# SSD output inside the first expert stage, and attention's norm and projections in one stage

## The diff under test

The SSD output stage goes away; its work is placed in the expert stage of layer 0. Its weights take the place of the query weights, y takes ring slots 2 to 7, z slots 0 and 1. The first three heads' query weights go into the slots of tiles 0 to 2 once these are turned, the rest is loaded after the last product. Turned y goes through PSUM banks 3 and 4, the product through 5 and 6. The residual and the sum go through `total`. The norm stage goes away too; the attention projection loads x, norms four tiles, starts its projections, and turns the two context tiles between them. The opening and SSD projection stages only get other places for some buffers. Removed `ssd_output_stage` and `norm_stage` are seen in the kernel before.

```diff
 def peer_stage(...):
+        if ssd is not None:
+            wq = ssd[:, 0:PH * KD * 2 * P]
+            ring = ssd[:, PH * KD * 2 * P:].rearrange("p (s c) -> p s c", s=SLOTS)
+            so_w = wq.rearrange("p (m c) -> p m c", m=MX)
+            y = ring[:, 2:SLOTS, :]
...
+            yT = [sb("so_yT", [P, MX, P])[:], rows[:, 1].rearrange("p s c -> p (s c)").rearrange("p (m c) -> p m c", m=MX)]
...
         @block.sync
+            if ssd is not None:
+                load_z(0)
+                sp.dma_start(ng[:], ins["ssd_norm_g"]).then_inc(ng_in, 16)
+                for q_ in range(4):
+                    sp.dma_start(so_w[:, 4 * q_:4 * q_ + 4, :], ...).then_inc(so_in[q_], 16)
+                    if q_ == 0:
+                        load_z(1)
+                load_residual(0)
+                load_gate(0)
             sp.dma_start(gain[:], ...)
             load_mods(0)
...             # keys, iota
+            elif ssd is not None:
+                load_z(2)                 # waits: tile 0 gated
+                load_first_head(0)        # waits: tile 0 turned; ring slot 2
+                load_residual(1)
+                load_z(3)
+                load_first_head(1)
+                load_first_head(2)
+                load_z(4)
+                load_z(5)
+                for t in range(1, NT - 1):
+                    store_row(t)
+                    sp.wait_ge(y_stored, 16 * t)
+                    load_residual(t + 1)
+                    if t == LAT - 1:
+                        load_gate(1)
+                sp.wait_ge(y_full, NT)
+                for head in (3, 4, 5, 6, 7, 0, 1, 2):
+                    load_wq(head)
+                load_x(1)
...
         @block.gpsimd
+                if ssd is not None:
+                    if n == 0:
+                        pool.wait_ge(y_gated, NT)
+                    if 2 <= n < 5:
+                        pool.wait_ge(projected, n - 1)
+                    if n == 5:
+                        pool.wait_ge(y_turned, 4 * NT)
...
         @block.tensor
+            def turn_y(t):
+                pe.wait_ge(y_gated, t + 1)
+                for q_ in range(4):
+                    n = 4 * t + q_
+                    if n >= 2:
+                        pe.wait_ge(y_copied, n - 1)
+                    for m in range(4):
+                        at = (4 * q_ + m) * P
+                        mm = nc.tensor.transpose(k.ps[:, 3 + n % 2, m * P:(m + 1) * P], y[:, t, at:at + P], k.ident[:])
+                    mm.then_inc(y_turned, 1)
+            def mix_y(t):
+                if t >= 1:
+                    pe.wait_ge(y_read, t)
+                pe.wait_ge(y_copied, 4 * (t + 1))
...             # 32 products into banks 5 and 6
+            if ssd is not None:
+                turn_y(0)
+                turn_y(1)
+                mix_y(0)
+                turn_y(2)
+                mix_y(1)
             for half in range(2):
                 turn_h(0, half)
+            if ssd is not None:
+                turn_y(3)
+                mix_y(2)
+                project(0)
+                turn_y(4)
+                turn(0)
+                score(0)
+                mix_y(3)
+                turn_y(5)
+                project(1)
+                turn(1)
+                score(1)
+                mix_y(4)
+                project(2)
+                turn(2)
+                score(2)
+                mix_y(5)
...
         @block.vector
+            def copy_yT(t):
...
+                dve.wait_ge(y_squared, t + 1)
+                for q_ in range(4):
+                    n = 4 * t + q_
+                    dve.wait_ge(y_turned, n + 1)
+                    V.tensor_tensor(yT[t % 2][:, 4 * q_:4 * q_ + 4, :], k.ps[:, 3 + n % 2, :]..., ALU.mult).then_inc(y_copied, 1)
...
+                gate_y(0)
+                gate_y(1)
+                copy_yT(0)
+                gate_y(2)
+                copy_yT(1)
             scale_gain(0)
+                add_y(0)
             mean(0)
             invert_root(0)
             scale_h(0)
             shift_h(0)
+                copy_yT(2)
+                gate_y(3)
+                add_y(1)
+                copy_yT(3)
+                gate_y(4)
+                add_y(2)
+                copy_yT(4)
+                gate_y(5)
             for u in range(2):
                 for level in range(LEVELS):
                     rank(u, level)
+                if ssd is not None and u == 0:
+                    add_y(3)
+                    copy_yT(5)
+                if ssd is not None and u == 1:
+                    add_y(4)
+                    add_y(5)

 def attention_project_stage(...):
+        parts = ((0, LAT), (LAT, NT))
...             # sync: x 0 to 3, gain, modulation, first weights; x 4 and 5, their modulation; the rest
         @block.tensor
+            for t in range(LAT):
+                turn(t)
+            pe.wait_ge(copied, LAT)
             pe.wait_ge(small_in, 32)
             for m in range(NM + 1):
+                if m in (2, 4):
+                    turn(LAT + m // 2 - 1)
+                if m == AH:
+                    pe.wait_ge(copied, NT)
...
         @block.vector
+            find_scales(0)       # after the squares of four tiles
+            for t in range(LAT):
+                norm(t)
+            find_scales(1)
+            for t in range(LAT, NT):
+                norm(t)
```

More of the change, by code:

```diff
@@ L95, in load_modulation_weights @@
         sp.wait_ge(free, value)
-    sp.dma_start(w[:, slot, :], k.ins["ada_w"][g]).then_inc(w_in, 16)
+    sp.dma_start(w[slot], k.ins["ada_w"][g]).then_inc(w_in, 16)
     sp.dma_start(b[:, slot, :], k.ins["ada_b"][:, g * BANK:(g + 1) * BANK]).then_inc(b_in, 16)
@@ L107, in modulate_on_pe @@
                 at = kt * BANK + j * P
-                mm = nc.tensor.matmul(out, k.cs[:, kt, :], w[:, slot, at:at + P], start=kt == 0, stop=False)
+                mm = nc.tensor.matmul(out, k.cs[:, kt, :], w[slot][:, at:at + P], start=kt == 0, stop=False)
             else:
@@ L227, in _ @@
                 V.tensor_tensor(x[:, t, :], x[:, t, :], sh[:, r, :], ALU.add).then_inc(h_ready, 1)
[L230 to L330, removed]
@@ L970, in peer_stage @@
-def peer_stage(k, layer, tiles, src, dst, final, held=None, residual=None):
+def peer_stage(k, layer, tiles, src, dst, final, held=None, residual=None, ssd=None):
     nc, ins = k.nc, k.ins
@@ L994, in peer_stage @@
         EARLY = 5 if held is not None else SLOTS
+        if ssd is not None:
[3 more added lines that the diff above has]
+            y = ring[:, 2:SLOTS, :]
+            rows = sb("pe_rows", [P, 2, 2, D])
+            x, h = rows[:, :, 0, :], rows[:, :, 1, :]
+            yT = [sb("so_yT", [P, MX, P])[:], rows[:, 1].rearrange("p s c -> p (s c)").rearrange("p (m c) -> p m c", m=MX)]
+            ng = sb("so_ng", [P, MX])
+            yss, ysd, yrs = sb("so_ss", [P, NT]), sb("so_sd", [P, NT]), sb("so_rs", [P, NT])
+            so_in, ng_in, z_in = [k.sem(f"so_w_in{q_}") for q_ in range(4)], k.sem("so_ng_in"), [k.sem(f"so_z_in{s_}") for s_ in range(2)]
+            gate_in, res_in, head_in = k.sem("so_gate_in"), k.sem("so_res_in"), [k.sem(f"so_head_in{head}") for head in range(3)]
+            y_gated, y_squared, y_mean, y_root, y_inv = k.sem("so_gated"), k.sem("so_squared"), k.sem("so_mean"), k.sem("so_root"), k.sem("so_inv")
+            y_turned, y_copied, y_full = k.sem("so_turned"), k.sem("so_copied"), k.sem("so_full")
+            y_read, y_added, y_stored = k.sem("so_read"), k.sem("so_added"), k.sem("so_stored")
         if held is not None:
@@ L1013, in peer_stage @@
         diag = sb("pe_diag", [P, NDIAG, P])
[L1014 removed]
+        total, g2 = sb("pe_total", [P, D]), sb("pe_g2", [P, D])
+        if ssd is None:
+            x = sb("pe_x", [P, 2, D])
         if final:
@@ L1125, in project @@
                 t, head = u // PH, u % PH
-                if u < PH:
+                if ssd is not None and u < 3:
+                    pe.wait_ge(head_in[u], 16)
+                elif ssd is not None and u < 3 + PH:
+                    pe.wait_ge(wq_in[head], 16)
+                elif u < PH:
                     pe.wait_ge(wq_in[head], 16)
@@ L1133, in project @@
                     at = head * (KD * 2 * P) + kt * 2 * P
-                    mm = nc.tensor.matmul(k.ps[:, 0, 0:2 * P], hT[:, t % 2, kt, :], wq[:, at:at + 2 * P],
+                    moving = ring[:, 2 + u, kt * 2 * P:(kt + 1) * 2 * P] if ssd is not None and u < 3 else wq[:, at:at + 2 * P]
+                    mm = nc.tensor.matmul(k.ps[:, 0, 0:2 * P], hT[:, t % 2, kt, :], moving,
                                           start=kt == 0, stop=kt == KD - 1)
@@ L1163, in add_expert @@
                     pe.wait_ge(o_read, LAT)
+                if first == 0 and t == 1 and ssd is not None:
+                    pe.wait_ge(y_read, NT)
                 pe.wait_ge(diag_ready, n + 1)
@@ L1201, in mix_out @@
                 mm.then_inc(o_full, 1)
+            def turn_y(t):
```

(200 more changed lines are left out.)

178 lines of the change are left out of this document (41 added, 137 removed).

## The program it belongs to

```python
# end of the SSD mixer
y_out = rmsnorm(y * jax.nn.silu(z), norm_g) @ out_w          # 2048 -> 1024
x = x + g1 * y_out
# the expert mixer
h = modulate(x, norm_ffn_g[i], sh2, sc2)
q = (h @ w_q).reshape(bsz, length, PEER_HEADS, 2, PEER_DKEY // 2)
s = jnp.einsum('blhcd,hcnd->blhcn', q, sub_keys)
s_top, i_top = lax.top_k(s, PEER_TOPK)
...
best_s, best_pos = lax.top_k(cand_s, PEER_TOPK)
act = jax.nn.gelu(jnp.einsum('btd,bted->bte', hb, u_tab[ib]))
out = jnp.einsum('bte,bted->btd', gb * act, v_tab[ib])
x = x + g2 * out
# attention, layer 1
h = modulate(x, norm_mix_g[1], sh1, sc1)
q, k, v = jnp.split(h @ qkv_w, [DA_QK_DIM, 2 * DA_QK_DIM], axis=-1)   # then rope on q and k
```

## Where the time went without the edit

| | |
|---|---|
| time, median of 3 | 4911.37 us (4910.77 to 4919.15) |
| profiled execution | 4919.25 us, its span 4917.3 us |
| TensorE, VectorE, ScalarE, GpSimd busy | 87%, 58%, 38%, 32% of the span |
| SSD output stage | first load issued at 861.03 us, last VectorE instruction at 1053.81 us |
| experts of layer 0 | first load issued at 1058.65 us, last store issued at 3060.23 us |
| norm | first load issued at 3064.12 us |
| attention projection | first load issued at 3099.18 us |

### Profiler output for the unedited kernel

How to read it: one execution, slowest core, us unless ns; L and a number is a source line. 1 busy time by engine, 2 the same in 40 slices (tenths; PEclk the granted TensorE clock), 3 DMA queues, 4 the chain that set the end, 5 groups by cost and what they waited for, 6 DMA issues and landing times. The chain is left out here.

```text
span 4917.3 us, 44145 instructions
## 1 busy us (share of the span) xinstructions
PE 4257.0 (87%) x13470; PEld 2086.9 (42%) x13470; DVE 2835.7 (58%) x6686; ACT 1871.4 (38%) x5303; POOL 1595.8 (32%) x1414
## 2 busy tenths in 40 slices
PE   6999799978888888888888886899888888888887
PEld 4665366433433333333333332455543333333332
DVE  3330299226666666666666664215656666666665
ACT  2110265014444444444444443104434444444443
POOL 0000176004444444434344442000034444444443
PEclk8999999989999999999999999899999999999999
DMA  5542000449999999999999998210289999999998
GB/s 215 194 159 96 24 1 1 163 157 420 420 420 419 419 415 414 418 413 416 417 408 419 412 414 356 91 43 2 107 334 421 421 415 421 419 413 420 417 420 353
DMA packets 218108, 1512.88 MB, mean 308 GB/s; under 512 B 25400, under 2 KB 26360, under 8 KB 47248
## 3 DMA queue, kind: packets, MB, share of 16 engines
q0 software_dynamic: 184320, 1342.26, 66.1%
q1 hardware_dynamic: 33552, 167.81, 8.9%
HBM read 1494.15 MB, written 15.83 MB: 307 GB/s over the span
## 5 line engine op out<-in xcount | busy, mean ns | idle before, releaser
L1166 PE MATMUL ps<-pe_ring,pe_diag 128*128 128x512 f32 x3072 | 1497.6, 624 | 289.5 <-ACT pe_diag L1267 284.5
L1435 DVE CUSTOM_DVE_ANT_0 pe_ring<-pe_ring,pe_h 128x1024 f32<-128x1024 f32 x768 | 941.3, 1226 | 648.9 <-DMA pe_ring<-in_peer_uv,pe_ids 648.7
L1119 POOL DMA_INDIRECT pe_ring<-in_peer_uv,pe_ids x768 | 829.6, 1080 | 1357.5 <-PE ps L1166 1058.3
L1166 PE MATMUL ps<-held,pe_diag 128*128 128x512 f32 x2048 | 995.4, 623 | 188.4 <-ACT pe_diag L1267 186.4
L1166 PEld LDWEIGHTS ps<-pe_ring,pe_diag 128*128 128x128 f32 x3072 | 558.2, 195 | 1135.4 <-ACT pe_diag L1267 638.9
L1119 POOL DMA_INDIRECT held<-in_peer_uv,pe_ids x512 | 558.5, 1091 | 1290.4 <-PE ps L1166 692.7
L1259 ACT ACTIVATE pe_act<-pe_dot 128x1 f32<-128x1 f32 x1280 | 259.5, 203 | 1706.1 <-DVE pe_dot L1435 1704.1
L1435 DVE CUSTOM_DVE_ANT_0 held<-held,pe_h 128x1024 f32<-128x1024 f32 x512 | 627.6, 1226 | 425.6 <-DMA held<-in_peer_uv,pe_ids 425.6
L1166 PEld LDWEIGHTS ps<-held,pe_diag 128*128 128x128 f32 x2048 | 372.5, 195 | 751.0 <-ACT pe_diag L1267 415.2
L1267 ACT ACTIVATE pe_diag<-ident,pe_weight 128x128 f32<-128x128 f32 x1280 | 513.8, 401 | 42.0
L1263 ACT ACTIVATE pe_weight<-pe_act,pe_gates 128x1 f32<-128x1 f32 x1280 | 377.0, 295 | 46.4
(11 more groups left out here) (227 smaller groups left out, 4183.4 us busy)
## 6 DMA issues: line engine op xcount, KB each, us to landing
ip_wz<-in_ada_w SPq DMA_DIRECT2D x20, 2048.0 KB, 8.2
y<-in_w_xbc SPq DMA_DIRECT2D x24, 512.0 KB, 5.0
pe_ring<-in_peer_uv,pe_ids POOLq DMA_INDIRECT x768, 15.4
ada_w<-in_ada_w SPq DMA_DIRECT2D x4, 2048.0 KB, 13.6
ip_wz<-in_w_z SPq DMA_DIRECT2D x4, 2048.0 KB, 7.8
so_w<-in_ssd_out_w SPq DMA_DIRECT2D x4, 2048.0 KB, 18.5
pe_wq<-in_peer_q_w SPq DMA_DIRECT2D x8, 1024.0 KB, 19.2
ap_w<-in_w_qk SPq DMA_DIRECT2D x16, 512.0 KB, 3.5
```

Of the source, the lines that this page charges most:

```text
L1119: pool.indirect_dma_start(out=ring[:, n % SLOTS, :], out_offset=None, in_=ins[f"peer_uv{layer}"], in_offset=bass.IndirectOffsetOnAxis(ap=i ...
L1166: mm = nc.tensor.matmul(k.ps[:, 3 + 2 * (t % 2) + b, :], diag[:, n % NDIAG, :], ring[:, n % SLOTS, D + b * BANK:D + (b + 1) * BANK], start ...
L1435: V.tensor_tensor_reduce(out=ring[:, n % SLOTS, 0:D], in0=ring[:, n % SLOTS, 0:D], in1=h[:, t % 2, :], scale=1.0, scalar=0.0, op0=ALU.mult ...
```

## Timing with the edit

New time over old: 1.0018, so close to no change.

| | before | changed |
|---|---|---|
| time, median of 9 runs each | 4912.35 us (4910.18 to 4923.27) | 4929.16 us (4919.4 to 4930.96) |
| ratio | | 1.0018, 95% interval 1.0009 to 1.0026 |
| profiled execution, its span | 4919.25, 4917.3 us | 4920.0, 4918.2 us |
| the two groups of times | 4910.2 to 4912.4 (5 runs), 4919.2 to 4923.3 (4) | 4919.4 to 4921.9 (4), 4929.2 to 4931.0 (5) |

What follows compares the result with a forecast made beforehand. TensorE's products, then the query and ranking chain to the first gather, then full DMA engines to the expert stage's end were taken as the bound. 4911 + 26 - 7 = 4930; predicted 4929 us, range 4904 to 4948.

Steps and rivals of the forecast that it cites:

- The wait for the third z tile and the two banks: Layer 0's expert stage: second tile's last transposes wait for VectorE's copy behind tile 2's gating; first product near 905, +26 us.
- The 2 to 3 us at the lower clock after the idle: First product in layer 0's expert stage: TensorE's lower clock after its idle adds 2 to 3 us.
- The third tile's transposes behind the norm, +9: Layer 0's expert stage: the third tile's transposes wait for the first tile's whole norm, +9 us.
- the later seams, +8: Between later products in layer 0's expert stage: the later seams cost some 3 us each, +8 us.
- queries and the turning of h, 19: Among layer 0's products: three queries with their scores, and the turning of h, put in 19 us.
- The first slot free near 266 us after the first load: Layer 0's gather ring: slot 0 is released only after the last product (near 1117), near 1127.
- The query weights left over, about 12 us: After slot 0's release: 8 MB of late query weights share the full DMA; about 12 us of them remain.
- Sum of this part, +26: Layer 0's gather stream: the ninth gather is worth 1139 against 1113 before, +26 us.
- Attention, -7: Attention's start: a stage boundary, rope wait and two norms leave; about 10 saved, 4 given back, -7 us with smaller waits.
- the pace of the gathers, taken as given: Layer 0's gathers to the expert stage's end: DMA engines are full, so any shift moves the end one for one.
- The way to the other side: Tile 2's z lands early, first product near 880; stage end moves -1 to -5, time 4901 us; chance of faster 0.13.

## Looking back

### Why the prediction was right and where it was wrong

**The main cause of the outcome.** The kernel got 9 to 10 us slower within either group of times. Moving the SSD output into the expert stage delayed the stream of gathers by 26.7 us (at the 17th of VectorE's 768 dots, counted from the first load of the output work), and 23 of them are one wait: the second tile's transposes have two PSUM banks, so the last two of them wait for VectorE's copy, and VectorE stands before that copy in the gating of the third tile, whose z had not landed. With VectorE's copy ahead of that gating, and nothing else changed, the first product started 23.2 us after the stage's first load in place of 44.2, the 65th dot came 23.0 us earlier, and the kernel took 4898.34 us: 23 us less than the changed kernel in the lower of the two groups of times, and 12 less than the kernel before. Of the rest, the buffers' new places gave 8 us back, and attention's norm and projections in one stage 9.

**The wait for the third z tile and the two banks.** The forecast was that the first product starts 26 us later, as the second tile's last transposes wait for a copy behind the gating of the third tile; it was 25.6 (44.2 against 18.6 us after the first load). Right, in mechanism and size. The third z tile itself came 2.9 us later than before (gated 39.5 us after the first load, not 36.6), where about 4 were forecast. The Trainium skill (DMA: Bandwidth & Descriptors, Queues, rings and completion order) has it that each DMA engine takes the descriptors of one ring in their order, and the trace agrees as far as it shows it: the z tile was issued at 867.63 us behind the weights, and gated at 891.80, 24 us later. The 2 to 3 us at the lower clock after the idle were too many for this product: it took 29.33 us and had taken 28.43. Over all six tiles' products the clock cost 4.4 us.

**The third tile's transposes behind the norm, +9; the later seams, +8; queries and the turning of h, 19.** TensorE waited 6.8 us for the third tile, and the stretch between the two products grew by 7.9. The three later seams (stretches between two tiles' products) grew by 8.6 together, and queries, scores and the turning of h took some 18.5. The last product ended 256.1 us after the first load where the forecast had 1117 - 861 = 256, and 191.3 before.

**The first slot free near 266 us after the first load (1127 - 861), and with it the ninth gather.** It was issued at 265.4.

**The query weights left over, about 12 us.** Without these loads (and with other experts chosen) the 65th dot came 13.4 us earlier, at +13.3 against before, where the forecast's other terms make +14. Right within 1.4 us: the first 9 us of the loads pass before the ninth gather, so only a part of their 20 us remains. A later guess of 20 us, written for that run, left this out.

**Sum of this part, +26.** It was +26.7 at the 17th dot and at the 65th.

**Attention, -7.** The stretch from the last store of layer 0's experts to the first load of layer 1's was 9.3 us shorter, and with attention's part alone in the kernel before the lower group of times was 9 us down. The direction and the mechanism hold; the two late tiles' transposes give back 0.9 us each (the first of them stands at 3120.05 us, and the next products follow at 3120.92), not 2. TensorE's first 32 products took 14.0 us, and 16.8 before.

**The step that failed: the pace of the gathers, taken as given.** The forecast said that any shift of that stream moves the end one for one, so +26 at its start would be +26 at its end. The end moved 18.7. The first half of this held: with VectorE's copy ahead of the gating both the 65th and the 768th dot came 23 us earlier, and without the late query weights 13.4 and 14.0. What the sum left out is the pace. The changed kernel's gathers are faster, 2.538 us each against 2.548 from the 129th to the last. The kernel before with only the query weights and the ring placed where the changed kernel has them (and the stage's small buffers moved behind them) took 2.536 us each, reached its last dot 7.9 us earlier and was 8 to 9 us faster. That is a term of the diff, in its new places for buffers, and the forecast put it at nothing without a reason.

**The time.** 4929 us was forecast and 4929.16 measured, but the agreement is luck. The forecast's sum put +19 on the median of the three runs known, which was in the lower group; the measured median is in the upper group of the changed kernel, and that alone is worth 9 to 10 us. Group against group the change is +9 to +10 us, about half of the +19: the pace that was left out is 8 of the missing 9 to 10, and attention's part, 2.3 larger than forecast, most of the rest. Of the chances, 0.70 went to slower; the ratio is 1.0018 with an interval of 1.0009 to 1.0026, so it was slower, by less than 0.3%. The way to the other side, a first product near 18.6 us after the load, did not happen in the changed kernel. With the copy moved the product started after 23.2 us, and the 4898 us of that kernel are near the 4901 that were forecast for this way, again partly by luck: the stream stood at +3.7 at the 65th dot where the stage's end was to move by -1 to -5, and the pace gave 8 back.

**What stays open.** The +3.7 us that are left with the moved copy are -3.4 at the ninth gather (242.5 against 245.9) and +7.1 from there to the 65th dot; the changed kernel loses as much in the same stretch (+19.5 to +26.7), and without the late weights it gains 6 there. That points to the late weights, but no run has the moved copy without them. Which buffer's place changes the pace, and why, was not found out; nor why TensorE's clock falls in some executions and not in others.

### What to carry to other kernels

When two PSUM banks replace four, go through the in-order program of the engine that empties them: the reader may stand in another wait (here a DMA's) before the copy that frees a bank, and TensorE then inherits that wait. Work drawn under a product gains only if the resource behind the next step is freed earlier as well: eight gathers went out up to 66 us earlier, counted from the first load, the ninth, which needs a freed slot, 19.5 us later. When a change bundles parts, count one event (here each dot) from a common start in both traces: a step at once is a wait, a slow drift is a pace.

### What the runs showed that was not expected

Where the buffers of the expert stage lie in SBUF, among them a ring of 8 slots of 8 KB per partition, changed the rate of 1 MB gathers by 0.3 to 0.5%: 2.548 us each at the old place (2.545 in the run with attention alone), 2.536 to 2.538 at the new one (the changed kernel and the kernel before with the buffers placed). 8 us of 4900 come from it. The run that shows it moved the ring, the query weights and the stage's small buffers together.

These transfers come from HBM, and ran at 416 to 418 GB/s over 1840 us. The Trainium skill (DMA: Bandwidth & Descriptors, Where 436 GB/s comes from) puts the limit of the DMA side at 435.2 GB/s and says that for transfers from HBM a limit of about 358 binds; here, on one core, the measured 416 to 418 decide, nearer to the first.

TensorE's granted clock fell to 0.56 to 0.58 in the stretch of 377 to 396 us in three of six profiled executions (the kernel before, it with the buffers placed, and the changed kernel without the late weights; the product with the dt weights took 18.8 to 18.9 us) and stayed at 1.00 in the other three (10.9 us), behind the same products at full clock (1.00 from 340 to 377 us in all six). Each of the three with the drop lies in the upper group of its kernel's times, each of the others in the lower. These are six executions; that the drop makes the two groups is likely by its size, 8 us, and not shown beyond them.
